# Building the attention bias table at its point of use, with copies straight from one SBUF partition each

**Profiler page.** The page is one execution under the profiler, slowest core; times in us unless marked ns, Lnnn a source line. Parts: engine busy times, 40 slices in busy tenths (PEclk is TensorE's granted clock), DMA queues, the critical chain, the costliest instruction groups (busy, mean ns, idle before and its releaser), DMA issues.

```text
span 2563.5 us, 50134 instructions
## 1 busy us (share of the span) xinstructions
PE 2357.3 (92%) x18052; PEld 2269.9 (89%) x18052; DVE 1553.2 (61%) x2043; ACT 1146.8 (45%) x1620; POOL 693.1 (27%) x737
## 2 busy tenths in 40 slices
PE   7999988899999999879999999976899899977997
PEld 7999875799999998856899999976799899966997
DVE  6556775465545557853655575587665755575654
ACT  5445542344444446432454345355453445343542
POOL 4321220133213211300332142234532222224321
PEclk9999997999999999887999999988899999988999
DMA  5554331255545544221455445533355455531552
GB/s 205 180 177 160 107 120 66 75 167 182 180 133 189 185 146 137 99 83 41 139 174 197 140 164 194 175 115 115 134 191 193 151 185 188 182 107 66 197 193 102
DMA packets 99326, 380.12 MB, mean 148 GB/s; under 512 B 10975, under 2 KB 13151, under 8 KB 99208
## 3 DMA queue, kind: packets, MB, share of 16 engines
q1 hardware_dynamic: 99208, 378.56, 43.6%
HBM read 377.46 MB, written 3.16 MB: 148 GB/s over the span
## 4 chain that ended last, share of the span: by engine, by line
PE 52%; issue 32%; POOL 6%; DVE 5%; POOLq 2%; ACT 2%; DVEq 1%; DMA 0%; ACTq 0%; SPq 0%
PE bank L513 16%; PE bank L515 16%; PE bank L514 16%; POOL acc L1731 2%; POOL kd L1777 2%; POOLq L1729 2%; PE bank L546 1%; PE bank L547 1%; PE bank L548 1%; DVE h L1503 1%; DVE wlo L1201 1%; DVE xlo L1212 1%; DVE rstd L1206 1%; POOL midlo L1785 1%; ACT whi L858 1%
## 5 line engine op out<-in xcount | busy, mean ns | idle before, releaser
L1201 DVE TENSOR_TENSOR wlo<-raw,whi 128x1024 fp32r<-128x1024 f32 (+1 forms) x660 | 897.3, 1370 | 418.3 <-ACT whi L858 417.3
L858 ACT ACTIVATE whi<-raw 128x1024 fp32r<-128x1024 f32 (+1 forms) x660 | 727.7, 1116 | 627.9 <-PE bank L515 586.2
L513 PE MATMUL bank<-xhi,wlo 128*128 128x272 f32 (+1 forms) x3344 | 967.5, 289 | 5.9 <-DVE wlo L1201 3.4
L515 PE MATMUL bank<-xhi,whi 128*128 128x272 f32 (+1 forms) x3344 | 962.5, 288 | 0.0
L514 PE MATMUL bank<-xlo,whi 128*128 128x272 f32 (+1 forms) x3344 | 960.5, 287 | 0.0
L513 PEld LDWEIGHTS bank<-xhi,wlo 128*128 128x128 f32 x3344 | 638.1, 191 | 8.6 <-issue 4.8
L515 PEld LDWEIGHTS bank<-xhi,whi 128*128 128x128 f32 x3344 | 637.6, 191 | 0.0
L514 PEld LDWEIGHTS bank<-xlo,whi 128*128 128x128 f32 x3344 | 636.5, 190 | 0.2
L515 PE MATMUL bank<-hidhi,whi 128*128 128x272 f32 (+1 forms) x1408 | 401.7, 285 | 0.0
L513 PE MATMUL bank<-hidhi,wlo 128*128 128x272 f32 (+1 forms) x1408 | 400.4, 284 | 0.0
L514 PE MATMUL bank<-hidlo,whi 128*128 128x272 f32 (+1 forms) x1408 | 399.9, 284 | 0.0
(11 more groups left out here) (296 smaller groups left out, 2847.2 us busy)
## 6 DMA issues: line engine op xcount, KB each, us to landing
raw<-ffn_gu SPq DMA_DIRECT2D x352, 512.0 KB, 3.3
raw<-ffn_down SPq DMA_DIRECT2D x128, 704.0 KB, 4.1
raw<-mix SPq DMA_DIRECT2D x120, 512.0 KB, 3.3
raw<-rec SPq DMA_DIRECT2D x28, 512.0 KB, 3.5
raw<-kv SPq DMA_DIRECT2D x16, 512.0 KB, 4.2
raw<-att SPq DMA_DIRECT2D x16, 512.0 KB, 4.3
bias_rows<-rows SPq DMA_DIRECT2D x8, 256.0 KB, 4.6
bias<-bias_rows SPq DMA_DIRECT2D x1, 1536.0 KB, 8.6
```

The costliest lines, as they stand in the source:

```text
L513: pe.matmul(out, wlo[:, slot, w], xh(i), start=(i == 0), stop=False)
L515: mm = pe.matmul(out, whi[:, slot, w], xh(i), start=False, stop=(i == last))
L858: act.activation(whi[:, k, 0:cols], raw[:, k, 0:cols], ACT.Copy).then_inc(hi_made, 1)
L1201: dve.tensor_tensor(wlo[:, k, 0:cols], raw[:, k, 0:cols], whi[:, k, 0:cols].bitcast(F32), ALU.subtract).then_inc(lo_made, 1)
```

**Old kernel.**

- median of three executions: 2565.01 us
- profiled execution, time / span: 2565.33 us / 2563.5 us
- TensorE matmul, weight load: 92%, 89% of the span
- VectorE, ScalarE, GpSimd: 61%, 45%, 27%
- granted TensorE clock, mean: 0.952
- DMA: 378.56 MB on SP's queue, 43.6% of 16 engines

**Computes.**

```python
for l in range(DEPTH):
    x = macaron_ffn(...)
    xn = rms_norm_2(x, mix_pre_g[l])
    if l < N_A_LAYERS:
        m = recurrent_block(xn, ...)
    else:
        q = (xn @ attn_w_q[j]).reshape(bn, s, N_HEADS, HEAD_DIM)
        m = moba_attention(q, k_blk, v_blk, k_mean, rel_bias) @ attn_w_o[j]
    x = x + rms_norm_2(m, mix_post_g[l])
    x = macaron_ffn(...)
    if l == N_A_LAYERS - 1:
        k_blk, v_blk, k_mean = shared_kv(x, kv_norm_g, w_kv)
```

**Patch.** The one-hot matrix and the table are no longer loaded at the start but in the keys-and-values stage, into a part of SBUF that is free there. The matmul stands between tiles 7 and 8 of that stage, ScalarE's copy to `brow` ahead of its `xhi` of tile 7. The internal tensor `rows` is gone: after the last `kv` tile SP waits for `brow`, issues 8 copies that read one partition of `brow` 128 times each and write `bias_rows`, waits for all 8, and loads the bias. The loop of the first mixer has no copies in it. Sizes and layout of `bias_rows`, the bias load and the arithmetic are as before.

```diff
-            sp.dma_start(onehot[0:N_BUCKETS + 1, :], a["bucket_rows"]).then_inc(rel_in, 16)
-            sp.dma_start(relt[0:N_BUCKETS + 1, :], a["rel_rows"]).then_inc(rel_in, 16)
             sp.dma_start(vec[:, :], a["vectors"]).then_inc(vec_in, 16)
...
-            sp.wait_ge(brow_made, 1)
-            sp.dma_start(rows[:, :], brow[0:HEADS, :]).then_inc(rows_out, 16)
             stream(a["ffn_gu"], RING, 1, FFN_GU_QUADS - 1, CH8)
             stream(a["ffn_down"], 0, FFN_GU_QUADS, FFN_DOWN_QUADS, CH11)
-            sp.wait_ge(rows_out, 16)
-            stream(a["mix"], 0, FFN_QUADS, MIX_QUADS - HEADS, CH8)
-
-
-            with sp.Fori(0, HEADS) as hd:
-                for k in range(RING):
-                    load(a["mix"][(hd + MIX_QUADS - HEADS) * RING + k], hd + FFN_QUADS + MIX_QUADS - HEADS, k, CH8)
-                sp.dma_start(scratch[bass.ds(hd, 1), :, 0:512],
-                             rows[bass.ds(hd, 1), :].unsqueeze(1).to_broadcast([1, P, 512])).then_inc(brow_out, 16)
-            sp.wait_ge(brow_out, 16 * HEADS)
+            stream(a["mix"], 0, FFN_QUADS, MIX_QUADS, CH8)
...
             sp.wait_ge(tile_done, KV["j"])
+            sp.dma_start(onehot[0:N_BUCKETS + 1, :], a["bucket_rows"]).then_inc(rel_in, 16)
+            sp.dma_start(relt[0:N_BUCKETS + 1, :], a["rel_rows"]).then_inc(rel_in, 16)
             stream(a["kv"], RING, KV["q"] + 1, KV_QUADS - 1, CH8)
 
 
+            sp.wait_ge(brow_made, 1)
+            for hd in range(HEADS):
+                sp.dma_start(bass.AP(scratch.tensor, hd * P * 513, [[P * 513, 1], [513, P], [1, 512]]),
+                             brow[hd:hd + 1, :].unsqueeze(1).to_broadcast([1, P, 512])).then_inc(brow_out, 16)
+            sp.wait_ge(brow_out, 16 * HEADS)
             sp.dma_start(bias[:, :, :], bass.AP(scratch.tensor, P - 1, [[512, P], [P * 513, HEADS], [1, 3 * P]])
                          ).then_inc(bias_in, 16)
             ffn_weights(F6["q"], 6)
...
                 stage_tiles(q, j, x, n, (midhi, midlo), c, 8)
+
+                pe.wait_ge(rel_in, 32)
+                pe.wait_ge(tile_read, j + 7)
+                pe.matmul(bank[6][0:HEADS, :], relt[0:N_BUCKETS + 1, :], onehot[0:N_BUCKETS + 1, :],
+                          start=True, stop=True).then_inc(brow_done, 1)
...
                         split_hi(q + 1 + t // RING, t % RING, CH8, j + t + 1)
+                    if t == 7:
+                        act.wait_ge(brow_done, 1)
+                        act.activation(brow[0:HEADS, :], bank[6][0:HEADS, :], ACT.Copy).then_inc(brow_made, 1)
                     if t < 8:
                         x_hi(11, t, c)
```

More of the change, by code:

```diff
@@ L284, in program @@
         assert M[0] <= midbase + 2 * KD * T * 4
[L285 to L288, removed]
         sga, sgb = at("sga", [P, KD, T], F32, E), at("sgb", [P, KD, T], F32, E)
@@ L315, in program @@
         bias = at("bias", [P, HEADS, 3 * P], F32, E)
+        brow = at("brow", [P, 512], F32, E)
         R = [kvbase]
@@ L327, in program @@
         pt2 = at("pt2", [P, 2, 3 * P], F32, H)
+        onehot = at("onehot", [P, 512], F32, H)
+        relt = at("relt", [P, HEADS], F32, H)
         assert H[0] <= ebase
@@ L346, in norm_gain @@
             return vec[:, bass.ds(x * 8 + VEC["norms"] + k, 1)]
-        rows = nc.dram_tensor("rows", [HEADS, 512], F32, kind="Internal").ap()
         scratch = nc.dram_tensor("bias_rows", [HEADS, P, 513], F32, kind="Internal").ap()
@@ L390, in program @@
         kv_turned, kv_taken = sem("kv_turned"), sem("kv_taken")
-        rel_in, brow_done, brow_made, rows_out, brow_out, bias_in = (
-            sem(n) for n in ("rel_in", "brow_done", "brow_made", "rows_out", "brow_out", "bias_in"))
+        rel_in, brow_done, brow_made, brow_out, bias_in = (
+            sem(n) for n in ("rel_in", "brow_done", "brow_made", "brow_out", "bias_in"))
         s2_done, s2_max, s2_exp, s2_normed, s2_turned, s2_taken, o2_done, o2_hi, o2_lo = (
@@ L824, in scores2 @@
                           stop=True).then_inc(s2_done, 1)
-            pe.wait_ge(rel_in, 32)
-            pe.matmul(bank[6][0:HEADS, :], relt[0:N_BUCKETS + 1, :], onehot[0:N_BUCKETS + 1, :],
-                      start=True, stop=True).then_inc(brow_done, 1)
             pe.wait_ge(consts_in, 16)
-            pe.wait_ge(brow_made, 1)
             with pe.Fori(0, DEPTH) as l:
@@ L1147, in attention @@
                 inputs_from_h(13, 12, c)
-            act.wait_ge(brow_done, 1)
-            act.activation(brow[0:HEADS, :], bank[6][0:HEADS, :], ACT.Copy).then_inc(brow_made, 1)
             act.wait_ge(vec_in, 16)
```

**Outcome.** New time over old: 1.0287, so slower.

The changed kernel takes 2638.73 us (2635.53 to 2640.54), where the kernel before took 2564.69 us (2563.82 to 2565.33) in the same comparison: a ratio of 1.0287, 95% interval 1.0274 to 1.03, or 74.0 us more. The profiled execution has a span of 2642.4 us, 78.9 us more than the one of before; it lies some 5 us above the spans of about 2637 us that belong to the timed median, so differences between the two traces are a few us larger than those between the times.

A forecast was written before the change was run, and what follows sets the result against it. TensorE, busy for 92% of the span and needing weights, was taken as the bound. 2565.3 - 0.85 (start) + 82.0 (wait for copies, with the matmul's 1.6 inside) = 2646.5, stated as 2646; 8-in-10 range 2569 to 2665 us.

The forecast's parts named there:

- Part 4, the rate: Copies after the last `kv` tile: one partition serves sixteen engines at one engine's share, 26.2 GB/s, 80 us of data.
- Part 4, the chain: From the copies' issue at 2042.0 to the next FFN's first product at 2145.8 instead of 2063.8: 82.0 us later.
- Part 4, what stands behind what: SP issues eight copies at 0.4 us each, then waits some 80 us, holding the bias load and next FFN's first tiles.
- Part 3: Small matmul in the keys-and-values stage: 0.6 us wait plus about 1.0 us product, 1.6 us on TensorE, inside the big wait.
- Part 2: First mixer: eight copies and a 3.6 us wait leave layer 0, but they hid; gain 0, bounded at 0 to 1 us.
- Part 1: Start: without two small loads and the small matmul there, the chain to the first weight product comes 0.85 us sooner.
- nothing in F6: The FFN after the keys-and-values stage: after its delayed start nothing more is late; later loads wait on `wlo` as before.
- A: Rival on the copies: sixteen engines side by side, 5 us of data; 2570 to 2578 us; chance 0.15.
- B: Rival: fast copies, then bias and first FFN tile land at full 419 GB/s; 2565 to 2569 us; chance 0.06.
- C: Rival: the partition serves two engines at once, or heads 0 to 3 and 4 to 7 overlap; 40 us, 2606; chance 0.07.
- D: Rival: one partition is slower than an engine's share, 160 us of data; 2726 us; chance 0.09.

The follow-up runs named there:

- x5: Changed kernel with the eight copies as one transfer from partitions 0 to 7, each read 128 times: 2611.02 us, one execution.
- x6: Changed kernel with table columns repeated four times and one transfer from partitions 0, 4, ..., 28, each read 128 times: 2585.41 us, one execution.
- x3: Changed kernel with the wait for the copies and the bias load moved behind the next FFN's gate and up weight loads: 2632.36 us, ratio 1.0262.
- x10: Changed kernel without copies or their wait, bias read from kv weights, plus an early ScalarE activation before the wait for `h`; timed: 2568.28 us, ratio 1.0014.
- x2: Changed kernel without the eight copies and their wait, the bias load reading the keys-and-values weights instead: 2569.77 us, ratio 1.0016.
- x8: Changed kernel with one 128-partition transfer issued early in the keys-and-values stage, small product at its start, early ScalarE activation: 2563.50 us, ratio 0.999 to the kernel before.
- x7: x2 plus one small ScalarE activation between its waits for the vectors and for `h`: 2567.20 us, one execution.
- x4: Changed kernel with table columns repeated 16 times and one transfer reading 128 partitions 8 times each: 2582.61 us, ratio 1.0066.
- x9: x4 with rows 512 elements apart in HBM instead of 513, so contiguous; bias values differ: 2575.03 us, one execution.
- x1: Changed kernel with `brow` first written to a small HBM tensor and the eight copies reading from there: 2583.25 us, ratio 1.0064.

**Why the prediction was right, and where it missed.**

The forecast was 2646, the time is 2638.73: the slow copies stand ahead of F6's loads as forecast, and their price was near. Some terms were too large by a few us, the reason for the rate is not shown, and one part had the wrong sign.

**Part 4, the rate.** Right. Of the two ends, 5 us from a row of transfers over 128 partitions, and 80 us from the share of one engine, the second was the one near in kind: measured 75.5 us, at 27.8 instead of 26.2 GB/s. The reason that I gave for the number, sixteen engines served one at a time at the pace of one, stays unproven. What x5 and x6 show is a limit that neighbouring partitions share, and that it lies so near one engine's share is luck as far as these runs go.

**Part 4, the chain.** The steps in the order of the prediction:

| | predicted | measured |
|---|---|---|
| first copy issued | 2042.0 | 2044.56 |
| SP goes on | 2125 | 2120.07 |
| F6's first tile issued, then split | 2126, 2135.0 | 2120.87, 2128.48 |
| from there to F6's first product | 10.8 us | 10.78 us |
| F6's first product | 2145.8 | 2139.26 |

The largest mis-sized term is the time from the first issue until SP goes on: 83 us were predicted (2 us until data flow, 80 of data, 1 of landing) and 75.5 measured. The other is the landing of F6's first tile: 7.6 us and not the 9.0 of the earlier trace rows, probably since the last `kv` tile no longer moves ahead of it. Against these, the first copy was issued 2.6 us later than said. The last leg, with tile 15 at the slow pace of the earlier trace rows, was right: its products start every 0.21 us from 2131.89 until about 2136, and the tile takes 4.9 us where 5.1 were said.

**Part 4, what stands behind what.** Half right. The prediction let SP issue eight copies in 3 us and then wait. In the trace the issues themselves last 55.6 us. For the sum it is the same, but not for the cure: x3 shows that moving the wait alone gives 6 us of 74.

**Part 3.** Predicted a gap of 0.6 us and a product of 1.0 us. The timeline of TensorE in after:

```profile
2040.15 1.02 PE L769 MATMUL bank<-onehot,relt 33*8 33x512 f32 x2 [0.83 <-DVE k L1572]
```

1.85 us, and 2.0 us by VectorE's timelines of before and x10, in which tile 7's `k` is 2.03 us early and tile 9's `z` level with before. It lies inside the big wait in after, as said, and comes out in the open where that wait is gone: x2 pays it, x8, whose product stands at the start of the stage, does not.

**Part 2.** Right: no gain. Between the same two instructions of VectorE, the first mixer took 332.9 us in before and between 333.1 and 337.8 us in the eleven kernels without the copies. That spread is not the change's; the second mixer, which no kernel touches, has 333.1 to 337.9.

**Part 1.** This is the step that failed. Predicted: the first product 0.85 us earlier; measured: 0.48 us later. `h` did come 0.96 us sooner. But the copy that the change took away at the start also carried ScalarE's table load. In before it read:

```profile
0.74 1.28 ACT L1150 ACT_TABLE_LOAD   x1 [0.74 <-PEq L1916]
```

There the load stood ahead of ScalarE's first wait, where nobody missed it. In after the first activation is the one that waits for `h`, and the load comes behind that wait, 1.28 us in front of `xhi`. I had counted the removed product and copy as work that "ended before `h` was there and cost nothing", which is true, and missed what else hung on the instruction. x7 puts it back and has the product at 15.60. VectorE's `xlo` adds 0.16 us (6.59 for 6.43).

**What came on top.** The prediction had "nothing in F6" as next late. In after, F6's first products start every 0.21 us too (2139.26 and 2139.71 above lie two products apart), after a gap of 1.7 us behind tile 15, which costs 1.6 us: the first hundred products take 14.1 us, against 12.5 in before. The granted clock of x10 (first) and x8 in six us from F6's start, and then that of x4:

```profile
2064.00:2070.00 6.00, 6.00 (x40) 6.00 (x40) 0.00 (x0) 0.00 (x0) 0.00 (x0) 0.72 0.28 87
```

```profile
2060.50:2066.50 6.00, 6.00 (x54) 6.00 (x53) 0.00 (x0) 0.00 (x0) 0.00 (x0) 1.00 0.28 89
```

```profile
2078.70:2084.70 6.00, 6.00 (x51) 6.00 (x52) 0.00 (x0) 0.00 (x0) 0.00 (x0) 1.00 0.28 87
```

x2, x7 and x10 lose 1.4 to 1.5 us there (13.9 to 14.0 us for the hundred), though their gap of 1.7 us is that of the earlier trace rows; before and x8 hold the full clock (2.4 GHz; x10 falls to the lower level, 1.2 GHz). These three have the small product in the middle of the stage, x8 and before do not. That place alone is not the cause: x4 and x9 have the product there too, and hold the full clock behind the same gap of 1.7 us. Theirs has 128 output rows; in x1, x3, x5 and x6, where it has 8 or 32, the hundred take 13.9 to 14.0 us again. Each is one trace, and the cause is open. With it the account of x2 comes near: 2.0 us for the product, 1.5 us for the clock and 0.6 us for the start (17.22 for 16.60), from its trace, against 4.1 us (1.8 to 6.7) in the times.

**The rivals.** A, B, C and D fall with the 75.5 us. x5 shows what C would have been, partitions 0 to 3 and 4 to 7 read side by side: a wait of 43.9 us and 2611.02 us, where C had 40 and 2606. A and B had a flaw that the prediction did not see: both had the copies at 419 GB/s or half of it, but x4 and x9 show that with the best source they take 18.5 us in this form, and 10.6 us with contiguous rows. A's price for a good source should have been about 2583 to 2585, as x1, x4 and x6 give; B was out of reach.

**What to carry to other kernels.**

Before a transfer reads few SBUF partitions many times, ask how many groups of neighbours it touches, and spread the data over them while it is still cheap: a matmul with repeated columns did it here for 0.07 us, and took 56 us off. When an instruction is taken out of a start-up, look at what rode on it, such as a table load that it pulled ahead of a wait. A late wait does not help against slow transfers in the same queue; issue them where the queue has nothing to do, and check in the timeline how long the issues themselves last.

**What was new about the hardware.**

- SP does not get rid of slow transfers at once: the eight issues of 256 KB lasted up to 10.3 us each in after, 55.6 us in all, and as long in all in x3. With HBM as the source the same eight issues took 5.26 us (x1).
- Reading few SBUF partitions: 27 to 31 GB/s from one at a time (after), 50 from partitions 0 to 7 (x5), 128 from 0, 4, ..., 28 (x6), where it is open what limits the last.
- Writing 1024 rows of 2 KB to HBM at a pitch of 513 elements went at 109 to 186 GB/s in the stretches shown of x1, x4 and x6, whose sources differ; contiguous rows took the wait from 18.5 (x4) to 10.6 us (x9).
- TensorE ran at its low clock for some 3 to 4 us at F6's start in x2, x7 and x10, after the same gap of 1.7 us behind which before, x8, x4 and x9 kept the full one; the cause is open.
